# Score matmuls on alternating halves of the array's rows, forgetting heads two a step

**Profile.** One profiled execution on the slowest core, in us unless ns is written; L12 is line 12 of the kernel. 1 busy time (PEld: TensorE's weight loads), 2 busy tenths in 40 slices (PEclk: granted clock), 3 DMA queues, 4 the chain that ended last, 5 costly groups with the idle time before them and its releaser, 6 DMA issues.

```text
span 1751.1 us, 22459 instructions
## 1 busy us (share of the span) xinstructions
PE 1699.0 (97%) x8010; PEld 1394.5 (80%) x8010; DVE 1296.8 (74%) x1309; ACT 1085.6 (62%) x1039; POOL 5.1 (0%) x17
## 2 busy tenths in 40 slices
PE   6999999999999999799999999999999999999997
PEld 5877877888787777678878888888888888788785
DVE  6566656445656665588898888888888888888886
ACT  5356555433435555477767677677677777777674
POOL 0000000000000000000000000000000000000000
PEclk9999999999999999899999999999999999999999
DMA  8632525555553342489999999899999899999993
GB/s 294 231 111 73 168 87 173 184 196 178 193 192 120 97 145 72 145 296 371 353 340 376 342 334 381 316 368 367 329 373 365 327 364 362 332 366 354 344 361 138
DMA packets 204030, 460.45 MB, mean 263 GB/s; under 512 B 10512, under 2 KB 13264, under 8 KB 203984
## 3 DMA queue, kind: packets, MB, share of 16 engines
q1 hardware_dynamic: 202816, 456.69, 73.1%
q0 software_dynamic: 592, 2.10, 0.3%
q10 hardware_dynamic: 576, 1.05, 0.2%
HBM read 458.76 MB, written 1.05 MB: 263 GB/s over the span
## 4 chain that ended last, share of the span: by engine, by line
PE 92%; DVE 3%; ACT 2%; issue 1%; SPq 1%; DMA 0%; DVEq 0%; ACTq 0%
PE ps L1171 27%; PE ps L1173 27%; PE ps L1172 27%; PE ps L1489 2%; PE ps L1498 2%; PE ps L1522 1%; PE ps L1403 1%; DVE w_lo L673 1%; ACT w_hi L396 1%; PE ps L1201 1%; PE ps L1302 1%; PE ps L1381 1%; PE ps L1301 1%; PE ps L1312 1%; DMA kv<-mem 0%
## 5 line engine op out<-in xcount | busy, mean ns | idle before, releaser
L673 DVE TENSOR_TENSOR w_lo<-raw,w_hi 128x2048 fp32r<-128x2048 f32 x433 | 985.2, 2290 | 246.8 <-ACT w_hi L396 246.7
L396 ACT ACTIVATE w_hi<-raw 128x2048 fp32r<-128x2048 f32 x433 | 829.8, 1918 | 284.2 <-PE ps L1173 277.8
L1171 PE MATMUL ps<-w_hi,x_hi 128*128 128x512 f32 (+1 forms) x2048 | 803.6, 392 | 9.2 <-DVE w_lo L673 5.0
L1173 PE MATMUL ps<-w_hi,x_lo 128*128 128x512 f32 (+1 forms) x2048 | 795.3, 388 | 0.0
L1172 PE MATMUL ps<-w_lo,x_hi 128*128 128x512 f32 (+1 forms) x2048 | 794.6, 388 | 0.0
L1171 PEld LDWEIGHTS ps<-w_hi,x_hi 128*128 128x128 f32 x2048 | 385.2, 188 | 92.2 <-DVE w_lo L673 7.6
L1173 PEld LDWEIGHTS ps<-w_hi,x_lo 128*128 128x128 f32 x2048 | 384.9, 188 | 80.1
L1172 PEld LDWEIGHTS ps<-w_lo,x_hi 128*128 128x128 f32 x2048 | 385.3, 188 | 76.3
L407 ACT ACTIVATE x_hi<-ps,gain 128x256 fp32r<-128x256 f32 x96 | 37.2, 481 | 50.3 <-PE ps L1201 50.3
L628 ACT ACTIVATE x_hi<-ps 128x512 fp32r<-128x512 f32 x48 | 28.7, 599 | 59.5 <-PE ps L1522 59.5
L684 DVE SCALAR_TENSOR_TENSOR x_lo<-ps,gain,x_hi 128x256 fp32r<-128x256 f32 x96 | 39.5, 477 | 25.0 <-ACT x_hi L407 24.9
(11 more groups left out here) (237 smaller groups left out, 858.6 us busy)
## 6 DMA issues: line engine op xcount, KB each, us to landing
raw<-w_e SPq DMA_DIRECT2D x336, 1024.0 KB, 7.0
raw<-w_ff SPq DMA_DIRECT2D x33, 1024.0 KB, 5.1
raw<-w_in SPq DMA_DIRECT2D x24, 1024.0 KB, 5.6
raw<-w_mkv SPq DMA_DIRECT2D x16, 1024.0 KB, 5.1
raw<-w_out SPq DMA_DIRECT2D x8, 1024.0 KB, 4.9
raw<-w_mq SPq DMA_DIRECT2D x8, 1024.0 KB, 5.0
raw<-w_mo SPq DMA_DIRECT2D x8, 1024.0 KB, 5.3
h<-x SPq DMA_DIRECT2D x1, 1024.0 KB, 5.0
```

What stands on the lines that cost most here:

```text
L396: act.activation(w_hi[:, n % SPLIT, :], raw[:, n % RAW, :], ACT.Copy).then_inc(hi_split, 1)
L673: dve.tensor_tensor(w_lo[:, n % SPLIT, :], raw[:, n % RAW, :], w_hi[:, n % SPLIT, :].bitcast(F32), ALU.subtract).then_inc(lo_split, 1)
L1171: pe.matmul(o, xh, wh, start=first, stop=False, **kw)
L1173: return pe.matmul(o, xl, wh, start=False, stop=last, **kw)
```

**Old kernel.**

| | before |
|---|---|
| median of 3 runs | 1755.38 us (1752.23 to 1757.17) |
| profiled execution | 1752.79 us, span 1751.1 us |
| TensorE busy | 1699.0 us (97%) |
| VectorE busy | 1296.8 us (74%) |
| ScalarE busy | 1085.6 us (62%) |
| mean granted TensorE clock | 0.996 |

**Computes.**

```python
q1, q2, k1, k2, v_d, q_f, k_f, v_f, f_logit = jnp.split(h @ w_in, SPLIT_POINTS, axis=-1)
...
s1 = jnp.einsum('bqhd,bkhd->bhqk', qb1, k1) * ATTN_SCALE
s2 = jnp.einsum('bqhd,bkhd->bhqk', qb2, k2) * ATTN_SCALE
p1 = jax.nn.softmax(jnp.where(causal, s1, -jnp.inf), axis=-1)
p2 = jax.nn.softmax(jnp.where(causal, s2, -jnp.inf), axis=-1)
o_d = jnp.einsum('bhqk,bkhe->bqhe', p1 - lam * p2, v_d)
sf = jnp.einsum('bqhd,bkhd->bhqk', qbf, k_f) * ATTN_SCALE + cb[..., None] - c_k
pf = jax.nn.softmax(jnp.where(causal, sf, -jnp.inf), axis=-1)
o_f = jnp.einsum('bhqk,bkhd->bqhd', pf, v_f)
```

**Modification.** Queries and keys of a differential head are stored so that its first map lies in the lower 64 partitions of a block of `qkt` and its second map in the upper 64. For this, the eviction of the first two chunks of the input projection permutes the columns, and VectorE's loop around the evictions is written out. The score matmuls of two maps are interleaved: first 128 query rows of map m, of map m+1, second 128 of map m, of map m+1. Forgetting heads get their scores two at a time, at the even steps, once both PSUM banks are free.

```diff
--- before.py
+++ after.py
@@ -84,7 +84,7 @@
 
     if m < 2 * N_DIFF:
         h, which = m // 2, m % 2
-        return 2 * which + h // 2, 4 + 2 * which + h // 2, HD * (h % 2)
+        return h, N_DIFF + h, HD * which
     h = m - 2 * N_DIFF
     return 8 + h // 2, 12 + h // 2, HD * (h % 2)
 
@@ -778,15 +778,17 @@
                 for tt in range(TT):
                     ins = dve.tensor_scalar(hn[:, tt, :], kv[:, tt, 0:D], root(N_MEM, tt), None, ALU.mult)
                 ins.then_inc(source_ready, 1)
-                with dve.Fori(0, 2) as i:
-                    for c in range(3):
-                        split(n0 + 3 + 2 * c, 6 * i)
-                        dve.wait_ge(unit_used, 6 * i + (n0 + 2 * c + 2))
-                        for tt in range(TT):
-                            ins = dve.tensor_scalar(proj[:, tt, bass.ds((3 * i + c) * COLS, COLS)], acc(c)[:, tt, :],
-                                                    root(3 * l, tt), None, ALU.mult)
-                        ins.then_inc(acc_free, 1)
-                        split(n0 + 4 + 2 * c, 6 * i)
+                for c in range(6):
+                    split(n0 + 3 + 2 * c)
+                    dve.wait_ge(unit_used, n0 + 2 * c + 2)
+                    for tt in range(TT):
+                        o, x = proj[:, tt, c * COLS:(c + 1) * COLS], acc(c % 3)[:, tt, :]
+                        if c < 2:
+                            o = o.rearrange("p (h w d) -> p w h d", h=N_DIFF, w=2)
+                            x = x.rearrange("p (w h d) -> p w h d", h=N_DIFF, w=2)
+                        ins = dve.tensor_scalar(o, x, root(3 * l, tt), None, ALU.mult)
+                    ins.then_inc(acc_free, 1)
+                    split(n0 + 4 + 2 * c)
 
                 dve.wait_ge(fl_done, l + 1)
                 for tt in range(TT):
@@ -1290,16 +1292,18 @@
                     pe.matmul(o, f0, tri[:, :], start=True, stop=False)
                     pe.matmul(o[:, P:SEQ], f1, tri[:, 0:P], start=False, stop=True).then_inc(ck_done, 1)
 
-                def scores(i):
-                    for m in item_maps(i):
-                        if m >= 2:
-                            pe.wait_ge(masked, MAPS * l + m - 1)
-                        elif m == 0:
-                            pe.wait_ge(ck_used, N_FOX * l + 1)
-                        bq, bk, p0 = map_blocks(m)
-                        q, k = qkt[p0:p0 + HD, bq, :], qkt[p0:p0 + HD, bk, :]
-                        pe.matmul(ps[:, 4 + m % 2, 0:P], q[:, 0:P], k[:, 0:P], start=True, stop=True)
-                        pe.matmul(ps[:, 4 + m % 2, P:SPAN], q[:, P:SEQ], k, start=True, stop=True).then_inc(scored, 1)
+                def scores(m):
+                    if m >= 2:
+                        pe.wait_ge(masked, MAPS * l + m)
+                    else:
+                        pe.wait_ge(ck_used, N_FOX * l + 1)
+                    for tt, a, b in ((0, 0, P), (1, P, SPAN)):
+                        for x in (m, m + 1):
+                            bq, bk, p0 = map_blocks(x)
+                            ins = pe.matmul(ps[:, 4 + x % 2, a:b], qkt[p0:p0 + HD, bq, tt * P:(tt + 1) * P],
+                                            qkt[p0:p0 + HD, bk, 0:b - a], start=True, stop=True)
+                            if tt:
+                                ins.then_inc(scored, 1)
 
                 def turn_p(i):
                     if i < N_DIFF:
@@ -1327,8 +1331,8 @@
 
                 pe.wait_ge(qk_kept, 8 * (l + 1))
                 for s in range(ITEMS + 2):
-                    if s < ITEMS:
-                        scores(s)
+                    if s < N_DIFF or s < ITEMS and s % 2 == 0:
+                        scores(item_maps(s)[0])
                     if s in KV_STEPS:
                         u = 15 + KV_STEPS.index(s)
                         if u % 2 == 0:
```

**After the run.** About level: a run takes 0.36% less time than it did.

| | before | after |
|---|---|---|
| median, 12 runs each | 1754.88 us (1752.19 to 1761.68) | 1749.1 us (1747.4 to 1751.9) |
| profiled execution, span | 1751.1 us | 1746.2 us |
| TensorE busy | 1699.0 us | 1690.4 us |
| mean granted clock, profiled execution | 0.996 | 0.993 |

The ratio of the times is 0.9964, with a 95% interval of 0.9953 to 0.9974. By the ratio the kernel became 0.36% faster; the medians are 5.8 us apart.

The account below looks back on a forecast made before the run. The prediction took TensorE to bound the attention stage. Gains of 1.7 us from differential and 0.8 us from forgetting heads made 2.5 us a layer, 5 us in two, hence 1750.4 us, range 1746 to 1756.

Parts of the forecast that it names:

- Where the work is bound: Attention stage: TensorE never pauses with weight units between steps; without them it waits for mask, exponential and turn.
- The size of the overlap: Score matmuls of a pair: a map's second pass overlaps its neighbour's first, 1.3 us to about 0.9, chance 0.7.
- The differential heads: Four pairs of differential maps between weight units in each layer: 4 x 0.4 = 1.7 us saved, all on the path.
- The forgetting heads: Attention steps of the paired forgetting heads: 0.8 us gained a layer, less than their matmuls save.
- the loop that the prediction named: Later forgetting pairs: wait until both banks are read, then scores, mask at 0.9 us, exponential at 1.0 us, turn.
- The first pair: First forgetting pair: partly fills the 1.03 us for which the turn at 153.30 waited.
- The step behind it: Next turn, at 155.29: waits for the exponential begun at 154.44, so little comes back there.
- The sum: Both layers' attention: 2.5 us saved a layer, 5 us in two, giving 1750.4 us.
- The rival: Attention: no overlap, two-step loop 0.4 us longer three times a layer, bubbles, 1759 us; slower by over 0.3%: chance 0.09.

**Why the prediction was right, and which of its steps were off.**

The main cause of the measured gain is that two maps whose queries and keys lie in opposite halves of the partitions have their score matmuls at the same time. A pair took 1.50 us from its first pass to the next work before and 0.86 us after. With pairs, order, waits and banks of the change kept but both maps of a pair in one half, a pair took 1.50 us again and the kernel 1757.58 us, against 1749.1 us with the change and about 1755 us without.

**Where the work is bound.** The prediction took TensorE as the bound of the attention stage, with waits for mask, exponential and turn only where no weight unit lies between the steps. This held, but for one wait of a unit, 0.26 us: after the change the waits of the turns are the only larger ones, 0.5 to 1.0 us each.

**The size of the overlap.** This term was too small: "a pair falls from 1.3 us to about 0.9". It took only a second pass to run under the neighbour's first, 0.4 us saved a pair. The passes start two and two, and 1.50 - 0.86 = 0.64 us is saved. Both figures hold about 0.2 us in which TensorE changes from 128-row to 64-row matmuls and back: before, from its start to the next start, a short matmul took 0.32 us behind other work and 0.22 us behind scores, and a long one 0.52 us ahead of other work and 0.44 us ahead of scores. Without it, that is 1.3 us to 0.66 us, a full overlap. The page "TensorE: Matmul & The Clock Gate" of the Trainium skill (Packing small matmuls) says that matmuls on different row groups run concurrently; by that rule the traces agree, 0.86 us a pair against 1.50.

**The differential heads.** Forecast were 4 x 0.4 = 1.7 us a layer, all on the path (0.43 us a pair before rounding). Four pairs save 4 x 0.64 = 2.6 us, of which 2.2 us were on the path: at one pair the unit behind started 0.33 us later than at the others, because it waited (0.26 us idle) for ScalarE's 1.02 us eviction of its bank. With the differential heads changed alone the kernel took 1750.19 us, and layer 0's attention was 2.18 us shorter.

**The forgetting heads.** Forecast were 0.8 us a layer, less than their matmuls save. The direction was right, the size was not: they gave 1.6 us. Before, a forgetting map took 0.85 us from its first pass to the next work, two of them 1.7 us; a pair takes 0.86 us, so four pairs save 3.4 us. The unit at step 7 started 1.2 us earlier than the differential heads account for, mainly because step 7 has no scores ahead of it any more, and the last four steps gave another 0.4 us. The rest came back as waits for the exponential, by the loop that the prediction named, in which a pair's scores must wait until both banks are read and the turn then waits for mask and exponential. The turns of the first item of three pairs now waited 0.56, 0.86 and 0.65 us, while the last item's turn waited 0.51 us instead of 0.87. The first pair was to fill part of the 1.03 us for which the turn of the last differential head had waited; that wait stayed at 1.02 us, since the pair takes no longer than the single map did. The step behind it gave 0.2 us, little, as forecast. With the forgetting heads paired alone the kernel took 1751.01 us, and layer 0's attention was 1.60 us shorter.

**The sum.** Forecast were 2.5 us a layer, 5.0 us in two and a time of 1750.4 us; measured were 1749.1 us, 5.8 us less. The total came close partly by luck, because two errors offset each other: the overlap was taken too small, and the cost of a lower clock was left out. On the path of the profiled executions the two layers gained 3.80 + 3.85 = 7.65 us, half as much again as forecast. Of this, 1.1 us went at the end of layer 0's attention, where the granted clock was 0.57 from 172 to 176 us (mostly the lower level, 1.2 of 2.4 GHz) against 1.00 before. Another 1.4 us went in the gather ahead of the experts, which took 6.73 us at a clock of 0.50 almost to its end instead of 5.32 us at 0.50 for its first 3 us alone. That leaves 5.1 us, and the two spans differ by 4.9 us.

Runs at the same mean clock say the same. At 0.992 the kernel before took 1756.1 us (median of 4) and the changed one 1749.1 us (of 6); at 0.993 they took 1755.3 us (of 4) and 1748.3 us (of 2). There the gain is 7.0 us. At other levels, with one run of the changed kernel each, it lies between 6.1 us (0.994) and 9.0 us (0.991). The changed kernel's mean clock was a little lower, 0.9918 over 12 runs against 0.9924 over 27, which were taken with the experiments, and within one kernel 0.001 of it goes with about 1 us.

Whether the change itself lowers the clock stays open. In the one profiled execution of each kernel, TensorE was busy for 2.84 of 4 us ahead of the fall at the end of layer 0's attention, against 3.93 before. But layer 1 has the same waits and no fall, and with the forgetting heads paired alone TensorE was busy for 2.84 of the 4 us from 172 us on and the clock stayed at 1.00. It fell there with the differential heads changed alone, and also with both maps of a pair in one half, so neither the paired forgetting steps nor the overlap is needed for it. The kernels whose trace shows this fall have VectorE's eviction loop written out, and the two without the fall have not; with one execution each that is no shown cause.

**The rival.** The way to the other side was: no overlap, a two-step loop that is 0.4 us longer three times a layer, and 1759 us. Its condition did not hold. Its loop was wrong too: with both maps of a pair in one half, and so without overlap, the attention of layer 0 was 0.3 us shorter than before the change. By the turn behind the unit of step 7 it was 0.57 us ahead; the first pair of forgetting heads fills part of the wait of the last differential head's turn, 0.37 us instead of 1.03, and step 7 has no scores. The last four steps lost only 0.27 us. That this kernel's median of 1757.58 us lies above the 1755.35 us of the kernel before goes mostly with the clock: at a mean clock of 0.992 it took 1756.8 us (median of 2), the kernel before 1756.1 us (of 4).

**What to carry to other kernels.**

Matmuls that use 64 of the 128 rows are worth laying out so that the ones ready together lie in opposite halves of the partitions; the gain is in where the operands lie, not in how the instructions alternate. Count what a saved TensorE stretch uncovers: an eviction that the longer stretch hid, or the chain of mask, exponential and turn when the lookahead is traded for pairs. Compare runs at equal granted clock where a difference of a few us is to be read: the runs of the kernel before went from 1752.3 us at a mean clock of 0.996 to 1761.1 us at 0.988.

**What was not expected of the hardware.**

- The halves run ahead of each other. With both matmuls of map m issued ahead of those of map m+1, the short passes of m+1 are recorded as starting with the short passes of m, ahead of m's long ones, and the pair takes the same 0.86 us. "TensorE: Matmul & The Clock Gate" of the Trainium skill (What overlaps and what doesn't) says that matmuls start and end in the order of the program. The trace of this run shows otherwise for the starts of matmuls in opposite halves: by 0.23 us into the pair all four short passes had started. The 0.86 us agree with the records.
- Both passes of a float32 matmul overlap with the passes of the other half: the eight passes of a pair take 0.66 us, plus 0.2 us for the changes to 64-row matmuls and back.
- The stretches of low clock moved from one profiled execution to another: four of the six had one at the end of layer 0's attention, the kernel before and the one with the forgetting heads paired alone had none. With one such execution a kernel, it stays open whether that is the kernel or the execution.
